# A decoder step: the samples' threshold search, with ones counted by ScalarE's accumulators in place of a VectorE reduce

## The diff under test

VectorE's `tensor_reduce` goes. The comparison now raises the semaphore `passed`, which ScalarE waits for; ScalarE then runs four Copy activations, each over 128 x 129 of the bf16 tile in place, with the sum of each partition into the accumulator and from there into one column of `DCNT`. The matmul on TensorE waits for the same semaphore `dcmp_done` as before. On ScalarE the counts of a level's first slot stand ahead of its block copies and units, those of the second slot behind the block copies, and behind the first unit where a level has two.

```diff
             for t in range(4):
                 for lv in range(NPASS):
+                    here = BESIDE[t][lv]
+                    sample_counts(t, lv, 0)
                     if lv >= 5:
                         block_copy(t, lv)
-                    for u in BESIDE[t][lv]:
+                    if len(here) > 1:
+                        unit(here[0])
+                    sample_counts(t, lv, 1)
+                    for u in here[1:] if len(here) > 1 else here:
                         unit(u)
...
+            def sample_counts(t, lv, e):
+                if (t, lv, e) in DEC_SLOTS:
+                    act.wait_ge(passed, 3 * NBITS + DEC_SLOTS.index((t, lv, e)) + 1)
+                    for g in range(4):
+                        last = A(DCMP[:, g, :], DCMP[:, g, :], ACT.Copy, accum_out=DCNT[:, g:g + 1])
+                    last.then_inc(dcmp_done, 1)
...
-                link(V.tensor_tensor(DCMP, SDEC, cand[:, 6:10].unsqueeze(2).to_broadcast([P, 4, PAGE + 1]), ALU.is_ge))
+                V.tensor_tensor(DCMP, SDEC, cand[:, 6:10].unsqueeze(2).to_broadcast([P, 4, PAGE + 1]), ALU.is_ge)\
+                    .then_inc(passed, 1)
+                dve.wait_ge(passed, 3 * NBITS + k + 1)
                 V.tensor_scalar(CAND[:, 6:10], CAND[:, 6:10], BITS[:, k + 1:k + 2], None, ALU.bitwise_xor)
-                V.tensor_reduce(DCNT, DCMP, AX.X, ALU.add).then_inc(dcmp_done, 1)
```

## What the kernel has to compute

```python
score = indexer_scores(qi, wi, ki_all, valid[None])
_, idx = lax.top_k(score, n_sel)          # n_sel = 256 of 8193 keys, for each of the 8 samples
```

## Baseline

| what | value |
|---|---|
| median of three runs | 2527.39 us |
| the profiled execution | 2527.66 us, its span 2525.9 us |
| TensorE (PE), whole span | 2408.6 us busy, 95% |
| VectorE (DVE), whole span | 1701.1 us, 67% |
| ScalarE (ACT), whole span | 703.8 us, 28% |
| 1164 to 1196 us, of 32 us | PE 28.99, DVE 28.11, ACT 8.06 us busy |
| 1196 to 1245 us, of 49 us | PE 47.28, DVE 32.03, ACT 14.35 us busy |
| 1315 to 1346 us, of 31 us | PE 24.01, DVE 29.17, ACT 5.98 us busy |

### Its profile

One profiled execution on the slowest core, in us unless ns is written; L12 is line 12 of the kernel. 1 busy time (PEld: TensorE's weight loads), 2 busy tenths in 40 slices (PEclk: granted clock), 3 DMA queues, 4 the chain that ended last, 5 costly groups with the idle time before them and its releaser, 6 DMA issues.

```text
span 2525.9 us, 34141 instructions
## 1 busy us (share of the span) xinstructions
PE 2408.6 (95%) x12589; PEld 2007.1 (79%) x12589; DVE 1701.1 (67%) x2854; ACT 703.8 (28%) x1427; POOL 862.0 (34%) x916
## 2 busy tenths in 40 slices
PE   8899999999999999998998889999989999999997
PEld 7788888878887747897777667788878888878886
DVE  5665666577963287898688866435576666676875
ACT  2122222200033166662222245512212222210014
POOL 5444444445553101110000021413254444444561
PEclk9999999999999999999998889999999999999998
DMA  6021213374201303320000021112011312156301
GB/s 176 18 92 51 84 67 101 109 268 161 81 22 34 89 21 105 94 83 18 2 18 1 11 61 37 47 34 67 9 51 59 101 51 92 59 208 240 125 31 68
DMA packets 136932, 192.37 MB, mean 76 GB/s; under 512 B 18473, under 2 KB 85145, under 8 KB 136513
## 3 DMA queue, kind: packets, MB, share of 16 engines
q1 hardware_dynamic: 129328, 169.71, 20.1%
q0 software_dynamic: 7440, 20.49, 3.0%
HBM read 160.12 MB, written 30.06 MB: 75 GB/s over the span
## 4 chain that ended last, share of the span: by engine, by line
PE 84%; DVE 10%; issue 2%; POOL 2%; ACT 1%; DMA 1%; SPq 0%; DVEq 0%; POOLq 0%; ACTq 0%
PE ps L1913 37%; PE ps L2007 15%; PE ps L703 8%; PE ps L708 6%; PE ps L1040 4%; PE ps L770 2%; PE ps L2010 2%; PE ps L902 2%; PE ps L928 2%; PE ps L748 1%; PE ps L829 1%; PE ps L761 1%; PE ps L915 1%; DVE aux L1487 1%; DVE weight_ring L1575 1%
## 5 line engine op out<-in xcount | busy, mean ns | idle before, releaser
L1913 PE MATMUL ps<-big 128*128 128x258 f32 x1760 | 415.7, 384 | 13.0 <-issue 8.6
L1913 PEld LDWEIGHTS ps<-big 128*128 128x128 f32 x1760 | 336.9, 192 | 66.6 <-issue 15.0
L2178 ACT ACTIVATE down_weights<-ps 128x258 f32<-128x258 f32 x370 | 143.0, 387 | 725.1 <-PE ps L1913 718.3
L2438 DVE TENSOR_TENSOR down_weights<-ps,down_weights 128x258 f32<-128x258 f32 x330 | 139.7, 425 | 273.5 <-ACT down_weights L2178 197.2
L703 PE MATMUL ps<-acts,weight_ring 128*128 128x344 f32 x768 | 236.3, 458 | 0.0
L2007 PE MATMUL ps<-big,aux 128*128 128x258 f32 x840 | 196.9, 389 | 12.9 <-DVE big L2551 8.8
L703 PEld LDWEIGHTS ps<-acts,weight_ring 128*128 128x128 f32 x768 | 142.4, 191 | 77.9 <-issue 12.2
L2007 PEld LDWEIGHTS ps<-big,aux 128*128 128x128 f32 x840 | 162.7, 194 | 40.0 <-DVE big L2551 9.7
L2740 POOL TENSOR_TENSOR big<-weight_ring 128x256 f32<-128x256 f32 x100 | 80.0, 802 | 303.4 <-PE ps L1913 269.3
L708 PE MATMUL ps<-weight_ring,acts 128*128 128x256 f32 (+3 forms) x864 | 179.7, 363 | 0.0
L708 PEld LDWEIGHTS ps<-weight_ring,acts 128*128 128x128 f32 (+1 forms) x864 | 142.5, 180 | 26.8 <-issue 1.5
(11 more groups left out here) (445 smaller groups left out, 4628.4 us busy)
## 6 DMA issues: line engine op xcount, KB each, us to landing
big<-scratch_hidden SPq DMA_DIRECT2D x12, 2838.0 KB, 11.0
weight_ring<-ffn_wd SPq DMA_DIRECT2D x8, 2816.0 KB, 9.8
scratch_hidden<-down_weights SPq DMA_DIRECT2D x40, 516.0 KB, 2.8
weight_ring<-ffn_wg SPq DMA_DIRECT2D x20, 1024.0 KB, 7.8
weight_ring<-ffn_wu SPq DMA_DIRECT2D x20, 1024.0 KB, 9.0
down_weights<-ffn_wd SPq DMA_DIRECT2D x4, 2816.0 KB, 20.1
weight_ring<-w_in SPq DMA_DIRECT2D x9, 1024.0 KB, 5.7
big<-x_prompt SPq DMA_DIRECT2D x8, 512.0 KB, 5.8
```

Source lines behind the costliest of these rows:

```text
L1913: last = M(PS[:, 3 * e + bank, 0:TQ], lhs[:, i, :], rhs[:, i, :], start=begin and i == 0, stop=end and i == n - 1, skip_group_check=True)
L2178: A(st(e, c), PS[:, 3 * e, 0:TQ], ACT.Copy).then_inc(cp_done, 1)
L2438: V.tensor_tensor(out, PS[:, 3 * e + bank, 0:TQ], st(e, part), ALU.add).then_inc(add_done, 1)
```

## A guess before measuring

The prediction took TensorE to bound this part. New idle time of about 12 us in each of three groups, 36 us less some 4 us in the third, gave +32 us: 2560 us, with a range of 2542 to 2577 us.

## On the chip

The kernel now needs 1.7% more time.

The changed kernel takes 2571.97 us (median of 4 runs, 2571.55 to 2576.28), the kernel before 2529.97 us in 4 runs that include the three above. The ratio is 1.017, with a 95% interval of 1.015 to 1.019: the changed kernel is about 42 us slower. The profiled execution of the changed kernel spans 2570.4 us, 44.5 us more than before.

What follows compares the result with a forecast made beforehand.

Steps and rivals of the forecast that it cites:

- TensorE bounds the part: Counting steps: TensorE, busy 95% over the whole span, waits only 10.0 us for the reduce, so at most 10 us gain.
- The counts come late through ScalarE's order: Counts behind the previous level's copy-out, which waits for TensorE's unit: TensorE idles about 2.3 us, before 0 to 0.9.
- The size of one wait: After such a unit: copy-out 0.4 us plus one ScalarE count 1.84 us, about 2.3 us of TensorE idle.
- The sum over the slots: Counting slots of levels 2 to 6: about 12 us per group, 36 us less some 4 in the third: +32 us.
- level 2's second slot: Level 2's second slot, behind its first unit: 2 us, in two groups only.
- The terms of level 2: Level 2, per group: first slot 2 us; second slot 2 us, in two groups only.
- those of the block copies: Block copies ahead of the second slots of levels 5 and 6: another 1.7 and 2.4 us per group.
- those of levels 3 and 4: Both slots of each level: about 1.9 us per level and group, since VectorE's shorter chain gives part back.
- The other side: Counting steps: free ScalarE and VectorE's 0.6 us saved per step remove the 10 us of waits: 2517 us.
- The rival: The same case against the forecast, 2517 us; chance of faster by over 0.5% put at 0.03.

## Afterwards

### Why the prediction was right

The forecast was 2560 us, 33 us more than before, with a range up to 2577; measured were 2572 us, 42 us more. The direction and the main cause are right. The size is right in part by luck: a sum of waits alone leaves out some 17 us that the clock cost.

**TensorE bounds the part, so VectorE's saved time buys little.** Right, but the bound was set too low. The forecast said that at most 10 us could be gained, the time that TensorE waited for the reduces, though these were 21.9 us of VectorE's time. With the counting left out altogether, on both engines, the kernel took 2514.57 us against 2530.15, 16 us less (the two traces differ by 11 us in the stretch of the 32 counting steps, 6.7 us of them TensorE's idle time and 4.2 us its busy time). The changed kernel couldn't have won more than that, whatever ScalarE's count cost.

**The counts come late through ScalarE's order, and TensorE waits.** Right, and this is the main cause of the outcome. ScalarE, with time to spare, stood in front of a copy-out whose matmuls were not finished, with the comparison's result ready for 4.3 us (done at 1178.74, counting from 1183.04). When these matmuls ended, TensorE went on to the matmul that needs the counts and idled through the copy-out and the counting. The waits of that matmul are 43.0 us in 25 places, against 10.0 us in 9 before. With the counts moved ahead of the copy-out, and nothing else, the kernel took 2542.12 us, 30 us less than the changed kernel. The length of the counting matters as well: with one activation of four in the old place the kernel took 2540.68 us. TensorE waits for both, one behind the other.

**The size of one wait.** Too large. The sum took 4 x (268 + 191) ns = 1.84 us for one count, adding activations and accumulator reads. In the trace they overlap: the activations start 0.29 us apart though each lasts 0.30 us and its read 0.19, and the whole count takes 1.27 us (1183.04 to 1184.31). So TensorE idled 1.63 to 1.71 us at ten of the twelve first slots of levels 2 to 5 and not 2.3, and 0.57 us at several second slots.

**The sum over the slots.** The forecast took 12 us for each of three groups, less 4 us in the third where VectorE is the limit: 32 us. Its own terms for one group (2 and 2 us at level 2, 1.9 us each at levels 3 to 5, 1.7 and 2.4 us behind the block copies) add up to 13.8 us, or 11.8 us without level 2's second slot, so they give 35 us and not 32. Measured, new waits less the old ones that went, are 11.4, 8.6 and 8.8 us in the three groups, and 28.3 us of idle time in all. The terms of level 2 and those of the block copies were near; those of levels 3 and 4 were too large, as each of these levels changed by -0.6 to 1.5 us and not by 1.9: the count's matmul waits longer, but old waits for the reduce and for VectorE's mask went.

**The term that was missing: the clock.** The forecast counted idle time alone. TensorE's busy time in the stretch also rose, from 197.5 to 214.3 us for the same matmuls, with the mean granted clock falling from 0.97 to 0.91. Behind one wait a unit of 16 matmul instructions of 256 columns took 5.39 us at a granted clock of 0.68, a mix of the levels 1.2 and 2.4 GHz, where the same unit took 3.70 us before at a clock of 1.00. With TensorE given useless matmuls in the 20 longest waits the clock stayed at 1.00 and the kernel took 2553.84 us, 18 us less, so it is the idle time that brought the clock down. The share of the clock in the loss is read from the busy time, 16.8 us at most: over 1 us of it lies in the counting matmuls themselves, whose records are longer behind a wait at full clock too (0.39 us in place of 0.28). Idle time and busy time, 28.3 + 16.8 = 45.1 us, are the whole difference of the two traces. The waits were sized 4 us too high and the clock was put at nothing; as the two errors had opposite signs, the total came out only 9 us short. Nothing in the forecast's working says why its range should reach as far as 2572 us.

The Trainium skill, TensorE: Matmul & The Clock Gate, section "What's actually happening", says that the gate sets the clock by how busy the engine has been of late and knows a half and a full rate. By that rule, idle time on the critical engine also makes the work after it slower; the traces agree, with 0.91 over the changed stretch and 1.00 once the waits were filled.

**The other side.** The rival had ScalarE free at nearly every slot, the 10 us of waits gone, and 2517 us. ScalarE was idle most of the time, but not free: its own busy time was 94.64 of 260.3 us, while its next instruction waited for TensorE. A time near the rival's came only where nobody counted: 2514.57 us.

What the runs leave open: with the counts ahead of the copy-outs the kernel is still 12 us slower than before. Of the 29.1 us that the counting matmul waits there, 14.8 us stand behind the block copies of levels 5 and 6 (2.75 us at one second slot), 10.3 us at levels 3 and 4, where the way over VectorE and ScalarE is itself too long, and 4.0 us at level 2. No run removed them one by one, so what each costs in kernel time is not shown.

### What to carry to other kernels

Before moving work to an engine with a low busy share, look at what stands ahead of it in that engine's program at that moment: an in-order engine that waits for the bottleneck serves it only once that wait is over. Price such a move by the latency that the bottleneck sees (what stands ahead, plus the whole new operation), not by the busy time that the old engine loses. And look for a second cost of TensorE's waits: here 28 us of new idle time came with up to 17 us of slower work through the clock.

### What the runs showed of the hardware

- ScalarE's accumulator read overlaps the next activation: 128 x 129 activations of 300 ns with reads of 188 ns follow each other every 0.29 us, so four with their reads take 1.27 us and not 1.95.
- The granted clock fell behind some waits as short as 1.64 us, and not behind others of the same length. In the first group of the changed kernel the next matmuls were slower behind waits of 1.64, 1.71, 2.75 and 2.16 us (once by 1.69 us, about as long as the wait itself), and at full speed behind two more waits of 1.64 us and one of 1.71. With the counts ahead of the copy-outs a wait of 2.75 us was followed by a unit at its full speed of 3.70 us. The runs don't show what decides.
- 30.1 us of matmuls with unused results made the kernel 18 us faster, since most of them stood where TensorE idled. Shortening the waits is the better cure: the kernel with the counts ahead of the copy-outs still waited 29.1 us for them, and was 12 us faster still.
